# Expert matrices of a mixture-of-experts layer fetched as one transfer of 4 MB each in place of two of 2 MB

### What is the reference?

```python
def moe_ffn(hn, ...):
    logits = xt @ w_router + b_router
    top_logit, top_e = lax.top_k(logits, TOP_K)      # 4 of 32
    gate = jax.nn.softmax(top_logit, axis=-1)
    ...
    def expert_block(args):
        xblk, e = args
        gt = jnp.minimum(xblk @ w_gate[e] + b_gate[e], SWIGLU_LIMIT)
        up = jnp.clip(xblk @ w_up[e] + b_up[e], -SWIGLU_LIMIT, SWIGLU_LIMIT)
        hid = (up + 1.0) * (gt * jax.nn.sigmoid(SWIGLU_ALPHA * gt))
        return hid @ w_down[e] + b_down[e]
    yb = lax.map(expert_block, (xb, block_e))
    y = yb.reshape(n_rows, D) * row_gate[:, None]
    ...
```

### Which lines change?

A whole matrix is one `dma_start` of 4 MB on one semaphore. It is asked for when the whole slot is free (the count of its second half), and each reader waits for the whole. The order of the matrices, the ring and the arithmetic stay. In the gate and up matrices a partition's eight chunks lie together in memory (32 KB); in the down matrix they lie in two runs of 16 KB. The transfers of the front part of the layer keep their halves. `j` is the matrix, `GM` is 0, `KT` is 8 and `HALF` 4.

```diff
-            def half_at(j, h):
-
-                return ring[:, (GM + j) % 3, HALF * h:HALF * (h + 1), :]
+            def matrix_at(j):
+
+                slot = ring[:, (GM + j) % 3]
+                return slot if j < 2 else slot.rearrange("p (h k) n -> p h k n", h=2)
 
             def first_matrix(j):
 
-                for h in range(2):
-                    src = expert_w[j][0, :, HALF * h:HALF * (h + 1)] if j < 2 else expert_w[j][0, :, h]
-                    sp.dma_start(half_at(j, h), src).then_inc(w_in_slot[2 * ((GM + j) % 3) + h], 16)
+                sp.dma_start(matrix_at(j), expert_w[j][0]).then_inc(w_in_slot[2 * ((GM + j) % 3)], 16)
...
-            def half_of_expert(e, j, h, free):
+            def matrix_of_expert(e, j, free):
 
                 sp.wait_ge(*free)
-                src = expert_w[j][bass.ds(e, 1), :, HALF * h:HALF * (h + 1)] if j < 2 else expert_w[j][bass.ds(e, 1), :, h]
-                sp.dma_start(half_at(j, h), src.rearrange("o p k n -> (o p) k n")).then_inc(w_in_slot[2 * ((GM + j) % 3) + h], 16)
+                src = expert_w[j][bass.ds(e, 1)].rearrange("o p k n -> (o p) k n" if j < 2 else "o p h k n -> (o p) h k n")
+                sp.dma_start(matrix_at(j), src).then_inc(w_in_slot[2 * ((GM + j) % 3)], 16)
...
             with sp.Fori(0, n_pairs) as n:
                 e = expert_of(n)
                 for j in range(3):
-                    for h in range(2):
-                        half_of_expert(e, j, h, (lo_ready, at((n, 0), SPLIT, KT * j + HALF * (h + 1))))
+                    matrix_of_expert(e, j, (lo_ready, at((n, 0), SPLIT, KT * (j + 1))))
                 e = expert_of(n + (SLOTS + 1))
                 for j in range(3):
-                    for h in range(2):
-                        half_of_expert(e, j, h, (s_used, n * 6 + (S_USED + 2 * j + h + 1)))
+                    matrix_of_expert(e, j, (s_used, n * 6 + (S_USED + 2 * j + 2)))
...
-                for h in range(2):
-                    half_of_expert(e, j, h, (lo_ready, at((n_pairs, 0), SPLIT, KT * j + HALF * (h + 1))))
+                matrix_of_expert(e, j, (lo_ready, at((n_pairs, 0), SPLIT, KT * (j + 1))))
...
                 if c % HALF == 0:
-                    slot = 2 * m + k // HALF
+                    slot = 2 * m
                     act.wait_ge(w_in_slot[slot], base[m] + 16 if block is None else at(block, 32, base[m] + 16))
...
                 if c % HALF == 0:
-                    act.wait_ge(w_in_slot[2 * GM + c // HALF], at(b, 32, base[GM] + 48))
+                    act.wait_ge(w_in_slot[2 * GM], at(b, 32, base[GM] + 48))
...
                         if c % HALF == 0:
-                            pe.wait_ge(w_in_slot[2 * ((GM + j) % 3) + c // HALF], n * 32 + (base[(GM + j) % 3] + 32))
+                            pe.wait_ge(w_in_slot[2 * ((GM + j) % 3)], n * 32 + (base[(GM + j) % 3] + 32))
```

### Where does the old version spend its time?

How to read it: one execution, slowest core, us unless ns; L and a number is a source line. 1 busy time by engine, 2 the same in 40 slices (tenths; PEclk the granted TensorE clock), 3 DMA queues, 4 the chain that set the end, 5 groups by cost and what they waited for, 6 DMA issues and landing times.

```text
span 1553.4 us, 20430 instructions
## 1 busy us (share of the span) xinstructions
PE 1463.3 (94%) x6959; PEld 997.6 (64%) x6959; DVE 934.6 (60%) x1123; ACT 782.9 (50%) x982; POOL 455.1 (29%) x572
## 2 busy tenths in 40 slices
PE   8999979899999899999999999999999999999996
PEld 6778657687868766566475564655746647456472
DVE  5558876855347948457375573654836638457383
ACT  4554464555345547447265372552735627447262
POOL 4454380100003543133141341323313323133121
PEclk9999999999999999999999999999999999999999
DMA  7302200044022799999999999999999999999994
GB/s 283 116 34 108 109 1 28 0 162 164 0 107 97 301 399 421 415 414 421 417 419 415 417 424 419 418 415 420 421 420 409 423 412 420 410 407 422 412 391 179
DMA packets 54139, 468.77 MB, mean 302 GB/s; under 512 B 11407, under 2 KB 12560, under 8 KB 29522
## 3 DMA queue, kind: packets, MB, share of 16 engines
q1 hardware_dynamic: 43856, 451.22, 69.7%
q0 software_dynamic: 10048, 16.95, 4.4%
q10 hardware_dynamic: 194, 0.06, 0.0%
HBM read 456.52 MB, written 19.67 MB: 307 GB/s over the span
## 4 chain that ended last, share of the span: by engine, by line
PE 56%; DMA 20%; DVE 10%; ACT 6%; issue 5%; POOL 1%; POOLq 0%; ACTq 0%; SPq 0%; DVEq 0%
PE ps L1833 12%; PE ps L1374 12%; DMA ring<-in_w_up_dram 11%; PE ps L1819 11%; PE ps L1778 8%; DMA ring<-in_w_gate_dram 6%; PE ps L1541 5%; ACT wsp L1194 2%; DMA ring<-in_w_down_dram 2%; DVE wf L1923 1%; DVE extra L2447 1%; DVE wsp L2243 1%; ACT wf L875 1%; PE ps L1611 1%; ACT wsp_b L1194 1%
## 5 line engine op out<-in xcount | busy, mean ns | idle before, releaser
L2243 DVE TENSOR_TENSOR wsp<-ring,wsp 128x1024 fp32r<-128x1024 f32 x256 | 300.3, 1219 | 86.7 <-ACT wsp L1271 69.4
L698 POOL TENSOR_TENSOR guard<-guard 1x1 f32<-1x1 f32 x173 | 77.1, 445 | 655.4 <-ACT y_s L1287 201.8
L1833 PE MATMUL ps<-ring,xs_t 128*64 128x512 f32 x1024 | 223.3, 594 | 0.0
L1194 ACT ACTIVATE wsp<-ring 128x1024 fp32r<-128x1024 f32 x196 | 196.2, 1051 | 32.4 <-PE ps L1764 15.5
L1778 PE MATMUL ps<-wsp,x_hi 128*128 128x512 f32 x576 | 164.2, 409 | 23.0 <-DVE wsp L2243 22.0
L1374 PE MATMUL ps<-act_hi,wf 128*128 128x512 f32 x512 | 165.2, 403 | 4.0 <-issue 2.1
L1833 PEld LDWEIGHTS ps<-ring,xs_t 128*64 128x64 f32 x1024 | 72.1, 137 | 142.7 <-issue 142.7
L2243 DVE TENSOR_TENSOR wsp_b<-ring,wsp_b 128x1024 fp32r<-128x1024 f32 x128 | 152.5, 1221 | 10.8 <-ACT wsp_b L1271 10.4
L1778 PEld LDWEIGHTS ps<-wsp,x_hi 128*128 128x128 f32 x576 | 111.1, 196 | 61.2 <-DVE wsp L2243 36.1
L1923 DVE TENSOR_TENSOR wf<-ring,wf 128x1024 fp32r<-128x1024 f32 x64 | 84.4, 1323 | 97.0 <-ACT wf L875 96.9
L875 ACT ACTIVATE wf<-ring 128x1024 fp32r<-128x1024 f32 x80 | 84.3, 1055 | 115.4 <-PE ps L1374 60.2
(11 more groups left out here) (436 smaller groups left out, 2704.8 us busy)
## 6 DMA issues: line engine op xcount, KB each, us to landing
ring<-in_w_gate_dram SPq DMA_DIRECT2D x64, 2048.0 KB, 21.0
ring<-in_w_up_dram SPq DMA_DIRECT2D x64, 2048.0 KB, 24.3
ring<-in_w_down_dram SPq DMA_DIRECT2D x64, 2048.0 KB, 22.6
ring<-in_w_in_dram SPq DMA_DIRECT2D x6, 2048.0 KB, 12.1
ring<-in_w_ckv_dram SPq DMA_DIRECT2D x4, 2048.0 KB, 11.3
ring<-in_w_out_dram SPq DMA_DIRECT2D x2, 2048.0 KB, 10.0
ring<-in_w_cq_dram SPq DMA_DIRECT2D x2, 2048.0 KB, 10.0
ring<-in_w_co_dram SPq DMA_DIRECT2D x2, 2048.0 KB, 9.9
```

The costliest lines, as they stand in the source:

```text
L698: return pool.tensor_tensor(guard[:, i:i + 1], guard[:, 0:1], guard[:, 0:1], ALU.mult)
L1194: act.activation(split_w(c, 0), ring[:, m, k], ACT.Copy).then_inc(hi_ready, 1)
L1833: last = pe.matmul(ps[i * HP:(i + 1) * HP, bank], x[:, c % HALF, c // HALF * HP:(c // HALF + 1) * HP], ring[:, (GM + j) % 3, c, i * 512:(i ...
L2243: dve.tensor_tensor(split_w(c, 1), ring[:, (GM + c // KT) % 3, c % KT], split_w(c, 0), ALU.subtract).then_inc(lo_ready, 1)
```

### How long did it take before?

| | before |
|---|---|
| median of three runs | 1557.02 us (1555.4 to 1559.74) |
| the profiled execution: its time, its span | 1555.09 us, 1553.4 us |
| busy: TensorE, VectorE, ScalarE, GpSimd | 94%, 60%, 50%, 29% of the span |
| DMA queue of SyncE (q1) | 43,856 packets, 451.22 MB, 69.7% of 16 engines |
| chain that ended last: TensorE, DMA | 56%, 20% |
| gate, up, down: transfers of 2048 KB, median us from issue to landing | 64 each: 21.0, 24.3, 22.6 |

### What happened to the run time?

New time over old: 1.0067, so slower.

| | before | the change |
|---|---|---|
| median of 16 executions | 1557.27 us (1553.78 to 1561.81) | 1570.72 us (1560.2 to 1573.68) |
| ratio to before | | 1.0067, 95% interval 1.0055 to 1.0079 |
| profiled execution | 1555.09 us | 1573.68 us |

The change is slower by 0.67% of 1557 us, 10.4 us (8.6 to 12.3). Its times lie in two groups: six executions from 1560.2 to 1563.2 us, ten from 1570.7 to 1573.7 us, with nothing between. The ratio is over both (the means are 1568.2 us and, before, 1557.4 us), while the median of the change falls into the upper group. The profile is of the upper group, so it shows more loss than the average.

What follows compares the result with a forecast made beforehand. The stream of expert matrices was taken as the bound. A loss of 5 us at the first pair and 4 at the last, less perhaps 2 for fewer transfers, gave 1564 us, 8 in 10 between 1551 and 1586.

Steps and rivals of the forecast that it cites:

- The saturated stretch loses nothing: In the long middle, some 15 us of queue lie ahead of a request, so requests 4 to 7 us later still find work.
- The alternative of gaps of 2 us in each pair: If the spare queue is thinner than read, the stream stands 2 us in each of 15 pairs: 1594 us.
- The 6.9 and 3.8 us by which requests were said to move: First-half requests move to the second half's, 6.9 us later for a large block's gate matrix, 3.8 us for a small block's.
- The end, 4 us: Last pair: a large block starts on 4.2 MB, not 2.1, 5 us later, less 1.05 us already waited: 4 us lost.
- The start, 5 us: First pair: transfers follow the consumer, so the stream begins about one half later, 5 us lost.
- Fewer and larger transfers, 2 us gained: Over the kernel, fewer transfers perhaps take 2 us off the loss.
- a stream faster by 1.2% through runs of 32 KB: Gate and up runs of 32 KB raise the saturated stream's rate 1.2%, 11.5 us of some 960: 1554 us.

### Why was the prediction right, and where it was off?

The prediction was 1564 us, slower by 7 us: 5 us at the first pair of blocks and 4 at the last, less 2 for fewer transfers. The kernel got slower by 10.4 us (8.6 to 12.3), within the range. What was said of the long middle and of the end held; what was said of the start did not, and that its 5 us lie near what the first pair costs (10.4 us less the 3.4 us of the end is 7) is luck.

The main cause of the loss is the late request for one matrix, at the first pair of blocks, with a small gather that makes it later still. With two transfers asked for only when the whole slot is free, and nothing else changed, the kernel lost 6.2 us (3.7 to 8.7); with matrices only awaited as a whole it lost 3.4 us (1.4 to 5.6); with both, still in transfers of 2 MB, 9.7 us (6.7 to 12.6), and the change itself, with one transfer, 10.4 us. With the change kept and only that gather left out, 4.2 us of loss remain (2.3 to 6.1).

- **The saturated stretch loses nothing: right.** It was argued that requests a few us later still find work queued, since a transfer lands some 20 us after its request and needs 5 of them. Over 14 pairs the large blocks' gate matrices took 891.5 us before and 892.3 us with the change (890.3 to 894.7 us in the profiles of the other runs), and a matrix alone in its request still lands 17 to 20 us after it, of which 4.2 MB at 410 GB/s are 10. The alternative of gaps of 2 us in each pair did not come about. The 6.9 and 3.8 us by which requests were said to move are the lengths of rows that hold the requests of both halves; the requests lie 6.6 and 3.4 us apart, which changes nothing in the sum.
- **The end, 4 us: right, and near in size.** The last large block starts when all of its gate matrix is there. In the profiles the program then needs 80.9 us, and 81.0 us where only the waits were for the whole, against 77.2 us behind the second half's landing before. A part of this is TensorE's clock, which the prediction did not have: right behind TensorE's wait for that matrix the granted clock was 0.57 for 4 us in the change and 0.59 in the run with only the waits. In two other runs of the change, with the first gather left out or issued early, it stayed at 1.00 there, and the end took 79.7 and 79.5 us. So 2.3 to 2.5 us come with the clock at its upper level, and 3.7 us with a fall to 1.2 GHz. One profile of the kernel before, without its first gather, has an end of 80.0 us, with a clock of 0.57 over 8 us of the last small block, so the size of this term is not sure to a us. The windows behind the landing, in the change (landed at 1491.1 us) and in the change with the gather issued early (1484.3 us); the clock is the third number from the end:

```profile
1494.00:1498.00 4.00, 4.00 (x13) 3.10 (x12) 4.00 (x5) 4.00 (x6) 0.87 (x2) 0.57 0.88 373
```

```profile
1487.50:1491.50 4.00, 4.00 (x19) 3.32 (x18) 4.00 (x5) 4.00 (x5) 1.18 (x2) 1.00 0.91 393
```

- **The start, 5 us: the term was mis-sized, and reasoned wrongly.** The prediction let the whole stream begin one half later. It did not: the first small block's gate matrix was asked for at 538.2 us, where its two halves had gone at 536.2 and 537.8 us. The gap comes at the third matrix, down. Its slot is emptied by TensorE's down product, and before, the first half's request went out at 558.4 us, 3.5 us before the transfers ahead of it had landed (561.9 us). That was all the spare queue that the first pair has. Asked for as a whole, down goes at 564.1 us even where TensorE waits for nothing (the change without the gather), with the matrix ahead landed at 563.4 us: the spare is gone, and the time by which TensorE comes late to the down product is time without transfers. With the gather the request went 9.2 us later than that (573.3 us), and the next large block's gate matrix landed 9.8 us later (598.8 and 589.0 us).
- **What makes it late was not in the prediction at all.** TensorE has to transpose the first small block's rows ahead of the down product, and GpSimd gathers these rows (128 half rows) just then. In the profiled execution of the change TensorE waited 10.87 us for them (0.97 before), and down was asked for at 573.3 us: between 562 and 576 us the stream moved 74 GB/s, before 365 GB/s. Without this gather the change took 1561.9 us and the kernel before 1556.2 us; so the wait for the gather costs 6.2 us in the change and 1.9 us (0 to 3.9) in the kernel before (both by the ratios). It also makes the upper of the two groups of the change's times, 1560 to 1563 and 1571 to 1574 us: with the gather made to go out earlier, by moving one GpSimd operation behind it, all executions lay between 1560.7 and 1566.9 us.
- **Fewer and larger transfers, 2 us gained: not shown.** One transfer against two, at the same requests and waits, was 1.0067 against 1.0062, with intervals that overlap. The time that the packets took did not fall either (1087.8 us for an engine with the change, 1082.7 us before). The way in which the prediction could have been wrong, a stream faster by 1.2% through runs of 32 KB, did not happen, and no run shows that figure. But the size is not without effect: in two transfers of 2 MB all six executions lay from 1564.2 to 1570.5 us, where the change has none, and the profiled one lost 8.6 us up to the first large block's gate matrix in the loop, the change 14.1. Why the averages agree is open.

What stays open, too: how the 6.2 us of late requests alone are spread over its executions, since the one that was profiled was its fastest and shows a gap of under 2 us; and what the change's lower group does, of which no execution was profiled.

### What carries over to other kernels?

In this kernel the transfer stream is the bound, and a coarser unit of request cost where the queue is shallow, not where it is full. So find the request that goes out with the least spare time ahead of the end of the queue (here 3.5 us, in the first round, when the ring is still being filled), and ask what else could delay it. A small gather whose consumer stands in a queue ahead of the work that frees a slot becomes part of the stream's critical path. And a coarser unit of waiting cost once, at the last round, by a part of the time that one now waits for (3.4 us here, of the 5 us that half a matrix takes), and not in each round. Last, equal averages of two runs need not mean that a change does nothing: look at how the single times lie.

### What was not expected of the hardware?

**Large packets delay small transfers.** The gather of 128 half rows landed 9.2 us (median of 16) after its issue in the kernel before and 14.7 us after with the change. In the other profiles the medians are 9.1 to 9.3 us in the four with transfers of 2 MB and 14.7 and 14.8 us in the two with 4 MB. A single gather can come off better: in the profile with late requests and waits but transfers of 2 MB the first one took 10.0 us, in the change 14.7 us, and in the change with the gather issued early, 3 us ahead of the request for the up matrix, 10.6 us. The change's second gather, issued while the stream stood still, landed after 4.0 us. The Trainium skill, "DMA: Bandwidth & Descriptors", section "Queues, rings and completion order", says that each DMA engine goes round its queues and drains a whole packet of one, typically 9 to 17 descriptors, before it turns to the next. The trace agrees in that the gather pays for larger pieces beside it: between the change and that run with transfers of 2 MB only the size of the transfers, and with it of the packets, differs. Whether a packet of the profile is a packet in the Trainium skill's sense isn't shown. The two lines are the transfers to landing of the gather in the kernel before and in the change:

```profile
DMA to landing us min/median/max: 8.6/9.2/9.7
```

```profile
DMA to landing us min/median/max: 4.0/14.7/15.8
```

**A GpSimd operation stood behind VectorE's.** Ahead of the first gather GpSimd doubles a table of 128x129 numbers. This took 0.42 us where the change had it behind the gather, 1.39 us before and 3.47 us in the change. In the change three VectorE operations with two inputs in SBUF ran back to back over it (540.22 to 543.70 us), and GpSimd ended 0.27 us behind them. In the case before, VectorE's two such operations took 2.59 us, not 2.34, so with a pause between them, and GpSimd ended at 541.44 us. With matrices only awaited as a whole, GpSimd began 0.02 us ahead of VectorE's two operations (538.89 and 538.91 us) and took 0.40 us. The Trainium skill, "SBUF — State Buffer", section "SBUF: two separate sides", says that a VectorE operation with two SBUF inputs and a GpSimd operation that reads SBUF exclude each other for the whole instruction. The trace agrees, and shows that GpSimd can be passed over for several VectorE operations in a row; no run here took VectorE's operations away, so the cause is argued and not shown. The run with the doubling moved shows that it isn't the size of the operation: there a 1x1 operation in the same place took 2.61 us.

**TensorE's clock fell with the wait.** Behind the stand of 10.87 us the granted clock was 0.56 from 564 to 570 us (the level of 1.2 GHz for most of it), against 1.00 before. From the gathered rows to the end of the down product TensorE needed 15.7 us (563.38 to 579.08), against 13.1 us before (554.76 to 567.82) and 13.7 us in the change without the gather (554.46 to 568.13). The request for down hardly felt it: it went out 9.9 us behind the first transpose, against 9.7 us without the gather. So some 2 us of TensorE's time go with the lower clock behind this wait, and next to nothing of the stream's.
